# A mixture-of-experts loop whose first 128 token rows come from a one-hot product instead of a gather

### What does this kernel compute?

```python
def hier_moe(h, w_group, w_expert, w_gate, w_up, w_down):
    ...
    g_logits = (x @ w_group).astype(f32)
    grp = jnp.argmax(g_logits, axis=-1)
    ...
    top_v, top_i = lax.top_k(e_logits, TOP_K)
    gates = jax.nn.softmax(top_v, axis=-1) * p_grp
    ...
    def expert_block(args):
        xb, e = args
        hb = jax.nn.silu(xb @ w_gate[e]) * (xb @ w_up[e])
        return hb @ w_down[e]
...
    for l in range(DEPTH):
        h = rmsnorm(x, norm_mix[l])
        ...
        x = x + jnp.concatenate([ya, yb, yc], axis=-1) @ w_out[l]
        h = rmsnorm(x, norm_ffn[l])
        x = x + hier_moe(h, router_group[l], router_expert[l], expert_w_gate[l],
                         expert_w_up[l], expert_w_down[l])
    return rmsnorm(x, norm_final)
```

### Which lines change?

The rows of the first pair are no longer gathered. VectorE forms `onehot` from each token's rank in experts 0 and 1 (`held`), and TensorE multiplies `x` by it, which selects and transposes the rows at once. The other pairs are gathered into two buffers by turns and transposed as they are; the row scale is applied behind gate and up, as silu's scale and as a factor in the product with up. All 18 ring places are asked for in the router stage. The product, rank and token numbers that the router stage formed move into the expert stage.

```diff
-BEFORE = 15
+BEFORE = SLOTS
...
# router_block, vector
-            for k in range(2):
-                last = dve.tensor_tensor(prod[:].rearrange("p (t k) e -> p t k e", k=2)[:, :, k, :], ov[:, :, k, :],
-                                         cumr[:], ALU.mult)
-            link(last)
-            link(dve.tensor_reduce(rank[:].rearrange("p t k -> p (t k)"), prod[:], AX.X, ALU.add))
+            dve.scalar_tensor_tensor(T["held"][:], cumr[:, :, 0:2], 1.0, both[:, :, 0:2], ALU.add, ALU.mult)
...
# expert_block
-        xg = sb("xg", [D])
+        xg_own = sb("xg", [D])
...
+        xg = [sb("xg_hit", [D]), xg_own]
...
+        onehot = act_g[:].rearrange("p (t s) -> p t s", t=TT)
...
# sync
-            sp.wait_ge(sem["gathered"], 16)
-            for n in range(BEFORE, SLOTS):
-                load_piece(sp, l, T, args, sem, n)
...
# gpsimd
-            gather(0)
-            for q in range(1, PAIRS):
-                pool.wait_ge(sem["rows_scaled"], q)
+            gather(1)
+            pool.wait_ge(sem["weights_found"], 1)
+            for q in range(2, PAIRS):
+                pool.wait_ge(sem["gathered"], 16 * (q - 1))
+                pool.wait_ge(sem["xh_turned"], q - 1)
                 gather(q)
...
# tensor
+            pe.wait_ge(sem["onehot_ready"], 1)
+            for kt in range(KT):
+                for t in range(TT):
+                    last = pe.matmul(xT[:, P * kt:P * kt + P], x[:, t, :].rearrange("p (f k) -> p k f", k=KT)[:, kt, :],
+                                     onehot[:, t, :], start=(t == 0), stop=(t == TT - 1))
+                if kt == KT // 2 - 1:
+                    last.then_inc(sem["half_turned"], 1)
+            last.then_inc(sem["xh_turned"], 1)
             pe.wait_ge(sem["hit_ready"], 1)
...
             last.then_inc(sem["tokens_found"], 1)
+            pe.wait_ge(sem["xs_ready"], 1)
+            for half in range(2):
+                gate_up_half(0, half)
             pe.wait_ge(sem["gates_ready"], 1)
...
             last.then_inc(sem["weights_found"], 1)
-            turn_x(0)
-            pe.wait_ge(sem["xs_ready"], 1)
-            for half in range(2):
-                gate_up_half(0, half)
...
# scalar
-                act.activation(act_g[CAP:P, :], gu[e % 2][0:CAP, :], ACT.Silu).then_inc(sem["silu_done"], 1)
+                if e == 0:
+                    act.wait_ge(sem["scales_found"], 1)
+                act.activation(act_g[CAP:P, :], gu[e % 2][0:CAP, :], ACT.Silu, scale=scale_all[0:CAP, e:e + 1]).then_inc(sem["silu_done"], 1)
...
-            def scale_rows(q):
...
-                act.activation(xh[:], xg[:], ACT.Copy, scale=scale_of[:, q:q + 1]).then_inc(sem["rows_scaled"], 1)
...
# vector
-                dve.tensor_tensor(hid[CAP:P, :], act_g[CAP:P, :], gu[e_par][CAP:P, :],
-                                  ALU.mult).then_inc(sem["hid_ready"], 1)
+                dve.scalar_tensor_tensor(hid[CAP:P, :], gu[e_par][CAP:P, :], scale_all[CAP:P, e:e + 1], act_g[CAP:P, :],
+                                         ALU.mult, ALU.mult).then_inc(sem["hid_ready"], 1)
...
+            def first_tokens():
+
+                for half in range(2):
+                    dve.wait_ge(sem["xh_turned" if half else "half_turned"], 1)
+                    k = slice(4 * half, 4 * half + 4)
+                    last = dve.tensor_tensor(xs[:, k, :], xT.rearrange("p (k s) -> p k s", k=KT)[:, k, :],
+                                             each(T["ffn_w"][:, k], P), ALU.mult)
+                last.then_inc(sem["xs_ready"], 1)
...
+            dve.tensor_tensor(onehot.rearrange("p t (e s) -> p t e s", e=2).rearrange("p t e s -> p (t e) s"),
+                              spread(cst("count")[:, 1:CAP + 1], 2 * TT), each(held_rank, CAP),
+                              ALU.is_equal).then_inc(sem["onehot_ready"], 1)
```

More of the change, by code:

```diff
@@ L83 @@
 for _name, _w in [("ident", 128), ("stack", CAP), ("causal", 128), ("ones", 128),
-                  ("rows", 128), ("count", 128), ("token", TT), ("experts", NE), ("groups", NG), ("limits", MAX_ROUNDS)]:
+                  ("count", 128), ("token", TT), ("experts", NE), ("groups", NG), ("limits", MAX_ROUNDS)]:
     CONST[_name] = (_n, _n + _w)
@@ L101, in constants @@
     put("ones", np.ones((P, P)))
-    put("rows", np.tile(np.arange(CAP), (P, 2)))
     put("count", np.tile(np.arange(P), (P, 1)))
@@ L1218, in router_block @@
         both = sb("both", [TT, NE], BF16)
-        cumr = sb("cumr", [TT, NE])
-        prod = sb("prod", [TT * 2, NE])
+        cumr = T["cumr"]
         over = sb("over", [MAX_ROUNDS])
@@ L1223, in router_block @@
         e_f = sb("expert", [TT, 2])
-        rank = T["rank"]
         block = ctx.enter_context(nc.Block())
@@ L1309, in _ @@
             link(dve.tensor_scalar(T["rounds"][:], most[:, 1:2], 1.0, None, ALU.add))
[L1310 to L1313, removed]
 ROUTER_SEMS = ["small", "both_ready", "counted",
@@ L1391, in sb @@
             return ctx.enter_context(nc.sbuf_tensor(name, [P] + shape, dt))
-        xg = sb("xg", [D])
+        rank = sb("rank", [TT * 2])
         xs = sb("xs", [KT, P])
+        xg_own = sb("xg", [D])
         with nc.sbuf_tensor("hit", [P, 2 * TT, P], F32R) as hit:
             pass
-        xh = sb("xh", [D])
+        xg = [sb("xg_hit", [D]), xg_own]
         idx = sb("idx", [PAIRS], I32)
+        prod = xs[:].rearrange("p k s -> p (k s)")[:, 0:2 * TT * NE].rearrange("p (t e) -> p t e", e=NE)
         act_g = sb("act_g", [DE])
         hid = act_g
+        onehot = act_g[:].rearrange("p (t s) -> p t s", t=TT)
         hs = sb("hs", [FT, CAP])
@@ L1410, in small @@
             return T["arena"][:, spare_at[0] - n:spare_at[0]]
-        token_of, empty, scale_of = small(PAIRS), small(PAIRS), small(PAIRS)
+        token_of, empty = small(PAIRS), small(PAIRS)
         weight_of, scale_all = small(NE), small(NE)
         scale_hi = sb("scale_hi", [TT], F32R)
[L1415 to L1418, removed]
+        scale_lo, psum_, gidx = small(TT), small(TT), small(TT)
+        gate = small(2 * TT).rearrange("p (t k) -> p t k", k=2)
         gate_hi = sb("gate_hi", [2 * TT], F32R)
-        gate_lo = sb("gate_lo", [2 * TT])
+        gate_lo = small(2 * TT)
         one, pgrp, e2 = T["one"], T["group_parts"], T["e2"]
@@ L1449, in gather @@
             def gather(pair):
-                pool.indirect_dma_start(xg[:], None, T["rows"],
+                pool.indirect_dma_start(xg[pair % 2][:], None, T["rows"],
                                         bass.IndirectOffsetOnAxis(ap=idx[:, pair:pair + 1], axis=0),
                                         bounds_check=S - 1, oob_is_err=False).then_inc(sem["gathered"], 16)
-            pool.memset(xg[:], 0.0).then_inc(sem["rows_cleared"], 1)
+            pool.memset(xg[1][:], 0.0).then_inc(sem["rows_cleared"], 1)
             pool.wait_ge(sem["rows_cleared"], 1)
             pool.wait_ge(sem["idx_ready"], 1)
-            gather(0)
-            for q in range(1, PAIRS):
-                pool.wait_ge(sem["rows_scaled"], q)
+            gather(1)
[3 more added lines that the diff above has]
+                pool.wait_ge(sem["xh_turned"], q - 1)
                 gather(q)
-            pool.wait_ge(sem["rows_scaled"], PAIRS)
+            pool.wait_ge(sem["xh_turned"], PAIRS)
             pool.dma_reset(range(sem["gathered"].num, sem["gathered"].num + 1))
@@ L1516, in turn_x @@
             def turn_x(q):
-                pe.wait_ge(sem["rows_scaled"], q + 1)
+                pe.wait_ge(sem["gathered"], 16 * q)
                 for kt in range(KT):
-                    last = pe.transpose(xT[:, P * kt:P * kt + P], xh[:].rearrange("p (f k) -> p k f", k=KT)[:, kt, :],
+                    last = pe.transpose(xT[:, P * kt:P * kt + P], xg[q % 2][:].rearrange("p (f k) -> p k f", k=KT)[:, kt, :],
                                         ident)
@@ L1601, in high @@
                                    scale=weight_of[rows, b:b + 1]).then_inc(sem["y_hi_ready"], 1)
-            def scale_rows(q):
[L1605 to L1609, removed]
-                act.activation(xh[:], xg[:], ACT.Copy, scale=scale_of[:, q:q + 1]).then_inc(sem["rows_scaled"], 1)
             act.preload_act_table(ACT.Silu)
-            scale_rows(0)
             silu(0)
             for b in range(NE - 1):
-                if b % 2 == 0 and b < NE - 2:
-                    scale_rows(b // 2 + 1)
                 silu(b + 1)
@@ L1691, in body @@
                 low(b)
-            rk = rank[:].rearrange("p t k -> p (t k)")
+            rk = rank[:]
+            held_rank = T["held"][:].rearrange("p t e -> p (t e)")
+            count_of = T["cumr"][:].rearrange("p t e -> p (t e)")
             dve.sem_inc(sem["combined"], 2)
[L1695 to L1701, removed]
+            dve.tensor_tensor(onehot.rearrange("p t (e s) -> p t e s", e=2).rearrange("p t e s -> p (t e) s"),
+                              spread(cst("count")[:, 1:CAP + 1], 2 * TT), each(held_rank, CAP),
```

(33 more changed lines are left out.)

### What does the profiler show before the change?

One profiled execution on the slowest core, in us unless ns is written; L12 is line 12 of the kernel. 1 busy time (PEld: TensorE's weight loads), 2 busy tenths in 40 slices (PEclk: granted clock), 3 DMA queues, 4 the chain that ended last, 5 costly groups with the idle time before them and its releaser, 6 DMA issues. The chain is left out here.

```text
span 1637.4 us, 19842 instructions
## 1 busy us (share of the span) xinstructions
PE 1478.6 (90%) x7576; PEld 850.3 (52%) x7576; DVE 756.1 (46%) x1518; ACT 466.6 (29%) x844; POOL 48.2 (3%) x50
## 2 busy tenths in 40 slices
PE   4979999869999999999877899995899999999995
PEld 4759887633434343333366798875343443433432
DVE  4474557334444444334436745554244443433435
ACT  4534554312111121111244345533111211111112
POOL 1000000000000000000010000000000000000000
PEclk9979999979999999999988999997899999999998
DMA  6211115399999999999551121164899999999994
GB/s 223 97 39 67 50 52 228 123 367 419 419 420 418 420 418 419 419 419 419 239 175 39 40 78 56 52 267 185 358 418 420 418 419 418 419 418 420 419 419 183
DMA packets 87703, 462.41 MB, mean 282 GB/s; under 512 B 11184, under 2 KB 24240, under 8 KB 38320
## 3 DMA queue, kind: packets, MB, share of 16 engines
q1 hardware_dynamic: 82992, 452.64, 68.3%
q0 software_dynamic: 4608, 8.40, 1.4%
HBM read 463.10 MB, written 6.29 MB: 287 GB/s over the span
## 5 line engine op out<-in xcount | busy, mean ns | idle before, releaser
L1655 DVE TENSOR_TENSOR x<-x,side 128x512 f32<-128x512 f32 x256 | 163.9, 683 | 268.6 <-PE side L1512 268.6
L1482 PE MATMUL pz<-arena,xs 128*64 128x512 f32 x1088 | 253.2, 609 | 9.2 <-DMA arena<-in_expert_w_up 6.4
L1482 PE MATMUL pz<-e_raw,xs 128*64 128x512 f32 x960 | 221.9, 604 | 18.1 <-DMA e_raw<-in_expert_w_up 18.1
L1600 ACT ACTIVATE y_hi<-pz,arena 64x512 fp32r<-64x512 f32 x128 | 87.3, 682 | 324.7 <-PE side L1512 222.7
L474 PE MATMUL pz<-w_hi,a_hi 128*128 128x384 f32 (+1 forms) x448 | 168.4, 376 | 3.7 <-ACT arena L783 1.7
L1589 ACT ACTIVATE act_g<-pz 64x512 f32<-64x512 f32 x64 | 37.7, 589 | 448.8 <-PE pz L1482 448.8
L1495 PE MATMUL pz<-e_raw,hs 128*64 128x512 f32 x704 | 164.2, 598 | 1.2 <-DVE hs L1641 1.2
L474 PE MATMUL pz<-w_hi,a_lo 128*128 128x384 f32 (+1 forms) x448 | 161.6, 361 | 0.0
L474 PE MATMUL pz<-w_lo,a_hi 128*128 128x384 f32 (+1 forms) x448 | 161.2, 360 | 0.0
L1482 PEld LDWEIGHTS pz<-arena,xs 128*64 128x64 f32 x1088 | 75.1, 139 | 146.3 <-issue 139.8
L925 DVE SCALAR_TENSOR_TENSOR w_lo<-raw,norm_w,w_hi 128x384 fp32r<-128x384 f32 (+1 forms) x128 | 81.3, 648 | 149.1 <-ACT w_hi L734 148.9
(11 more groups left out here) (260 smaller groups left out, 1668.7 us busy)
## 6 DMA issues: line engine op xcount, KB each, us to landing
e_raw<-in_expert_w_down SPq DMA_DIRECT2D x88, 1024.0 KB, 27.0
arena<-in_expert_w_gate SPq DMA_DIRECT2D x68, 1024.0 KB, 26.3
arena<-in_expert_w_up SPq DMA_DIRECT2D x68, 1024.0 KB, 27.1
e_raw<-in_expert_w_gate SPq DMA_DIRECT2D x60, 1024.0 KB, 26.7
e_raw<-in_expert_w_up SPq DMA_DIRECT2D x60, 1024.0 KB, 27.1
arena<-in_expert_w_down SPq DMA_DIRECT2D x40, 1024.0 KB, 27.3
raw<-in_w_in SPq DMA_DIRECT2D x12, 1536.0 KB, 6.9
raw<-in_w_out SPq DMA_DIRECT2D x4, 2048.0 KB, 7.8
```

The lines of the kernel that those rows point to most:

```text
L1482: last = pe.matmul(gu[e_par][CAP * w:CAP * w + CAP, :], xs[:, kt, CAP * e_par:CAP * e_par + CAP], source[w][:, 512 * k:512 * k + 512], sta ...
L1600: act.activation(y_hi[CAP * par:CAP * par + CAP, 512 * c:512 * c + 512], yp[rows, :], ACT.Copy, scale=weight_of[rows, b:b + 1]).then_inc(s ...
L1655: dve.tensor_tensor(to, to, sum_of(q, i), ALU.add).then_inc(sem["combined"], 1)
```

### What were the times without the change?

| what | value |
|---|---|
| median of 3 runs (lowest to highest) | 1644.11 us (1639.22 to 1645.58) |
| the profiled execution: time, span | 1639.14 us, 1637.4 us |
| TensorE (PE) matmul busy | 1478.6 us, 90% |
| VectorE (DVE), ScalarE (ACT) busy | 756.1 us (46%), 466.6 us (29%) |
| mean granted TensorE clock | 0.96 of full speed |
| weight pieces, issue to landing | 26 to 27 us (median) |
| indirect gathers | 32, together 8.40 MB; 8.6 us from issue to landing (median) |
| TensorE waits for weights landing | 18.1 us and 6.4 us in all (the ring's two halves) |
| router stage of layer 1: product, rank, token numbers on VectorE | 0.48, 0.42 and 0.74 us |
| DMA, 360 to 780 us | share 1.0, 418 to 422 GB/s in each slice read |

### What was predicted before the run?

Weight loads at 419 GB/s were taken to set the expert loop's pace. Removing 8.1 us of DMA idle time plus 1.2 us of gathers gave 9.3 us less, hence 1635 us, range 1629 to 1641.

### Did it help?

About level: a run takes 0.3% less time than it did.

The kernel took 1638.07 us (median of 15 runs, 1635.27 to 1644.81) against 1644.11 us (15 runs, 1639.22 to 1648.81): ratio 0.997, 95% interval 0.9959 to 0.9981, or 3.1 to 6.7 us less. The forecast was 1635 us, in a range of 1629 to 1641. A change within 0.5% had been given 0.38 and a reduction by more 0.58, so the outcome held likeliest did not come.

The account below looks back on a forecast made before the run.

Parts of the forecast that it names:

- the price of the one-hot product: Start of the expert loop: 64 records at 0.125 us each at full clock, estimated twice that at half; end near 342.
- Gate and up: Layer 1's expert loop: they start at 343.2 us and release a ring place 3.65 us on at full clock, at 347.
- the clock, which the prediction did count: TensorE during the one-hot product: clock at 0.5, estimated to rise after some 4.5 us of this work.
- Both gaps close: Start of the expert loop in both layers: the DMA engines' idle stretches vanish, 8.1 us in all.
- the first gap: DMA idle at the loop's start, taken as the wait of the last three ring places for the first gather.
- One gather fewer: Expert loop of each layer: a gather of 0.26 MB is saved, 0.6 us twice, 1.2 us in the sum.
- The way to slower: First real gather, behind ten queued pieces, lands after 27 us; TensorE stalls about 12 us per layer, near 1649 us; slower 0.04.
- the row scales and silu's later start would hide: First expert of the loop: both hide behind the second expert, with no time charged in the sum.

### Why the direction was right and the size was not

**The main cause.** The gain was small because the one-hot product that stands in for the first gather took 15.5 us, so that the weights could be loaded on only a little sooner than before. The ring holds 18 pieces of weights, and once it is full nothing can be loaded until the first half of gate and up releases a place. The weights of the expert loop then come at 419 GB/s without a pause, so the end of this stream follows the first release. The change moved the release only from 32.7 to 31.2 us behind the start of the router stage in layer 1 and from 32.9 to 31.0 us in layer 2, 3.3 us together. By the bytes moved in the last slices, the weight stream ended about 1.7 us sooner in layer 1 and 2.1 us in layer 2, and the two loops with their router stages became 2.8 us shorter (992.4 to 989.6 us in the profiled executions). That the end follows the release was shown in both directions: with the first pair's product issued twice the releases came 30.5 us later than in the changed kernel and the ends 31.8 us; with a faster product the releases came 11.4 us sooner than in the changed kernel and the ends 7.4 us, about the 7.0 us that the DMA engines had idled there.

**The step that failed: the price of the one-hot product.** The prediction took 64 records (two for each of 32 fp32 matmuls) at 0.125 us each at full clock, from a matmul of the same shape in the mixers, and with a half-clock stretch in front came to some 10.4 us. It measured 15.5 us, 0.24 us a record, at a granted clock of 0.5 and of 1.0 alike. The row it was priced from reads neighbouring columns as its stationary operand; the product reads every eighth column of `x`, and its weight loads took 336 ns in the median where those of the matmul in the mixers took 192 ns. With neighbouring columns in the product, and the weights of the first two experts loaded in the matching row order, the loads took 192 ns, the product 9.5 us, and the kernel 1630.28 us, a ratio of 0.9932 (0.9916 to 0.9948) to the kernel before. So with the product near the length that the prediction had given it, the gain was there: 8.5 to 13.8 us less than before, where 9.3 us had been forecast.

The Trainium skill, "Advanced Engine Details and Errata", section Memory Cachelines, says that SBUF is read in lines of 16 bytes and that a read which meets another line at each access is slowed. Columns eight fp32 elements apart lie 32 bytes apart, each in a line of its own, and the measured 336 against 192 ns agrees in direction. The trace of the kernel before could have warned: its transposes of gathered rows, with the same step of eight columns, show weight loads of 193 ns, and its transposes of `x` with neighbouring columns 140 ns. The weight loads of the mixers' matmul, of the transposes of gathered rows and of the transposes of `x` before the change (duration in ns, least, median, most):

```profile
L516 PEld LDWEIGHTS side<-arena x24: 187/192/192, 134.2 to 942.3; 128*128 128x128 f32 x24
...
L1520 PEld LDWEIGHTS side<-const,xh x256: 185/193/230, 344.3 to 1578.5; 128*128 128x128 f32 x128
...
L665 PEld LDWEIGHTS side<-const,x x64: 138/140/223, 291.1 to 1124.7; 128*128 128x128 f32 x64
```

**What the product took and what it gave back.** Gate and up were forecast to start about 4.5 us sooner; they started 0.1 us later in layer 1 and 0.8 us later in layer 2. That the release still came sooner was owed to the clock, which the prediction did count. Before, the granted clock of TensorE was still 0.5 of full speed when gate and up began, and the first half took 5.5 us in layer 1 (347.66 to 353.14 us) and 6.4 us in layer 2. After, the clock had risen to 1.0 during the product, about 4 us into it in layer 1 and 6 us in layer 2, and the half took 3.9 us in both layers, near the 3.65 us forecast.

**Both gaps close: one did.** Both stretches in which the DMA engines idled at the start of the loop were forecast to go. Of 8.1 us of idle time 7.0 us were left. The gap ahead of the first gather went, and the one behind the full ring grew by nearly as much. Not holding back the last three places was worth nothing by itself: with the places held back again in the changed kernel the time was 1639.82 us, with release and ends where they were, and the kernel before with that part alone took 1648.66 us, 4.3 to 8.2 us more, since its first gather then shared the DMA engines with those pieces. The prediction had listed the first gap as the wait of those places; it is better read as a part of one quantity, the time until the first release less the time that 18 pieces take.

**One gather fewer: 1.2 us.** The transfer of one gather less per layer was counted at 0.6 us twice. No run isolated it. It agrees with the sum, as 1.1 us of idle time and 1.2 us of transfers make 2.3 us beside the measured 2.8 us.

**What did not happen.** The way to slower, a gather of the second pair that lands as late as a weight piece, did not come: the gathers landed 8.3 and 8.6 us after issue (median, two buffers) and 9.4 us at most, and no wait of TensorE for gathered rows stands in the list of waits. That the row scales and silu's later start would hide was right too: silu of the first expert ran at 360.83 us, 0.6 us into the matmuls of the second.

**What stays open.** The medians differ by 6.0 us and the ratio says 3.1 to 6.7 us, the compared stages 2.8 us. Profiled executions of kernels that share the mixers' code differ by up to 4.6 us in the part before the first router stage, so the missing two or three microseconds could not be placed. The median came inside the forecast range although only about 2.3 us of the 9.3 us came by the way that was forecast; that is in part luck.

In layer 2 the end stood still (496.13 and 496.17 us) though the release there came 1.8 us sooner, while in layer 1 the end came 2.8 us sooner for a release 1.5 us sooner. The weight stream is not the reason: in layer 2 it moved 418, 369 and 128 GB/s in the three slices of 5 us from 470 us behind the start of the router stage before the change, and 401, 318 and 31 GB/s after it, so it ended about 2 us sooner. But the last wait of TensorE for a piece of gate and up weights ended there at 467.8 us after the change, and before it TensorE began the same matmuls at 467.8 us without a wait; in layer 1 this wait ended at 467.9 us before and 465.1 us after. Why that piece came no sooner in layer 2 the traces do not show.

### What carries over to other kernels?

Where a ring of buffers is full before its first consumer has run, ask when that consumer first gives a place back; filling the last places sooner is worth nothing while the ring waits full, and can delay a small transfer that the consumer needs. Price a matmul from a row with the same step between the columns of its stationary operand, not only the same shape, and look at the weight loads beside the matmuls: the Trainium skill, "Perfetto Trace Analysis", section Identifying the Most-Contended Engine, judges the headroom of TensorE by MFU (the share of its peak that it computes) and by the busy share of its weight loads, and not by that of its matmuls. The trace agrees in part: matmuls were busy for 10.00 of 10 us in the product's slice and in the one behind it, loads for 10.00 and 5.11 us. But loads were busy all the time in the faster product too (2.00 of 2 us), so it was their duration, 336 against 192 ns, that told the two apart. If an operand has to be read at a step, see whether the other side can be stored in the matching order; here eight loads of weights in each layer with another row order, and a second layout of the norm weight, took that step away.

### What did the runs show of the hardware?

Plain fp32 matmuls of 128x128 with a new stationary operand each leave two records each. With columns 32 bytes apart 64 such records took 15.5 us, 0.24 us each, at a granted clock of 0.5 as at 1.0: 9 and 10 records touched a slice of two microseconds. With neighbouring columns 12 records touched such a slice at 0.5 and 21 at 1.0. So the step not only made the loads longer, it took away what the clock would have given.
